# Modulation-weight transfers begun from the synchronisation engine's queue instead of GpSimd's

## What was changed

Store loads go to SP's queue, with twelve semaphores of their own. The wait for the tile to be free and the wait for the semaphore's earlier use are now SP's; in the model, SP's clock is first brought up to TensorE's. Other small loads stay on GpSimd.

```diff
@@ new_core @@
     co.s_par = [sem(f"s_par{i}") for i in range(12)]
-    co.npar = 0
+    co.s_mod = [sem(f"s_mod{i}") for i in range(12)]
+    co.npar = co.nmod = 0
@@ counts @@
     return (pe_mark(co), co.s_dv.mark(), co.s_ac.mark(), co.s_po.mark(),
-            tuple(s.mark() for s in co.s_par if s.n))
+            tuple(s.mark() for s in co.s_par + co.s_mod if s.n))
+def load_mod(co, out, in_, free):
+    s = co.s_mod[co.nmod % len(co.s_mod)]
+    co.nmod += 1
+    co.sp.wait_ge(free)
+    if s.n:
+        co.sp.wait_ge(s.mark())
+    co.sp.t = max(co.sp.t, co.pe.t)
+    return co.sp.dma_start(out, in_).then_inc(s, by=16)
@@ Store.load @@
         l, b, k = BLOCKS[co.taken + len(self.ready)]
-        co.po.wait_ge(free)
-        landed = load_small(co, tile[:, :], co.A["mod_w_2"][l][k * P:(k + 1) * P, b * D:(b + 1) * D])
+        landed = load_mod(co, tile[:, :], co.A["mod_w_2"][l][k * P:(k + 1) * P, b * D:(b + 1) * D], free)
```

## What the kernel has to compute

```python
def adaln(cond, mod_w, mod_b):
    return jnp.split(jax.nn.silu(cond) @ mod_w + mod_b, 6, axis=-1)

# second block, for each of its two layers l (D = 1024, mod_w[l] is 1024 x 6144)
sh_a, sc_a, g_a, sh_f, sc_f, g_f = [m[:, None, :] for m in adaln(c, mod_w[l], mod_b[l])]
csh_a, csc_a, cg_a, csh_f, csc_f, cg_f = adaln(c_ctx, mod_w[l], mod_b[l])
hx = modulate(rms_norm_2(x, norm_mix_g[l]), sh_a, sc_a)
...
x = x + g_a * (y_x @ w_out[l])
```

## Where the time went without the edit

| quantity | before |
|---|---|
| time, median of 3 (lowest to highest) | 2477.51 us (2477.03 to 2478.65) |
| profiled execution, its own time | 2477.56 us |
| its span | 2475.8 us |
| PE busy | 2444.4 us (99%) |
| DVE busy | 1642.2 us (66%) |
| ACT busy | 1269.5 us (51%) |
| POOL busy | 254.0 us (10%) |
| queue q1 (hardware), moved | 397.07 MB |
| queue q0 (software, GpSimd's), moved | 85.78 MB |
| mean granted clock of TensorE | 0.998 |

### Its profile

One profiled execution on the slowest core, in us unless ns is written; L12 is line 12 of the kernel. 1 busy time (PEld: TensorE's weight loads), 2 busy tenths in 40 slices (PEclk: granted clock), 3 DMA queues, 4 the chain that ended last, 5 costly groups with the idle time before them and its releaser, 6 DMA issues. The chain is left out here.

```text
span 2475.8 us, 40486 instructions
## 1 busy us (share of the span) xinstructions
PE 2444.4 (99%) x16365; PEld 2138.0 (86%) x16365; DVE 1642.2 (66%) x2431; ACT 1269.5 (51%) x1818; POOL 254.0 (10%) x346
## 2 busy tenths in 40 slices
PE   8999999999999999999999999999999999999999
PEld 8998978889989988977888988798899898766998
DVE  5556786775576566876776657786666656575555
ACT  4444645554444445454554555655556444564443
POOL 1000000111102000000111200220000100152000
PEclk9999999999999999999999999999999999999999
DMA  8755455759968645556656545664356656655654
GB/s 286 241 181 184 149 184 157 281 185 299 270 205 275 196 150 172 177 171 219 241 201 196 190 142 180 190 196 138 119 172 193 205 179 222 195 174 201 197 186 145
DMA packets 240523, 485.44 MB, mean 196 GB/s; under 512 B 17712, under 2 KB 38456, under 8 KB 240272
## 3 DMA queue, kind: packets, MB, share of 16 engines
q1 hardware_dynamic: 215664, 397.07, 50.2%
q0 software_dynamic: 24672, 85.78, 10.7%
HBM read 478.47 MB, written 10.07 MB: 197 GB/s over the span
## 5 line engine op out<-in xcount | busy, mean ns | idle before, releaser
L162 DVE TENSOR_TENSOR wlo<-raw,whi 128x1024 fp32r<-128x1024 f32 (+3 forms) x786 | 915.8, 1173 | 601.5 <-ACT whi L214 600.3
L214 ACT ACTIVATE whi<-raw 128x1024 fp32r<-128x1024 f32 (+3 forms) x786 | 794.5, 1018 | 693.4 <-PE bank L227 644.4
L227 PE MATMUL bank<-xh,whi 128*128 128x256 f32 x2208 | 625.7, 283 | 2.9 <-DVE xl L162 2.5
L227 PE MATMUL bank<-xl,whi 128*128 128x256 f32 x2208 | 620.1, 281 | 0.0
L227 PE MATMUL bank<-xh,wlo 128*128 128x256 f32 x2208 | 620.1, 281 | 0.0
L227 PEld LDWEIGHTS bank<-xh,whi 128*128 128x128 f32 x2208 | 417.0, 189 | 14.7 <-issue 7.5
L227 PEld LDWEIGHTS bank<-xl,whi 128*128 128x128 f32 x2208 | 417.0, 189 | 0.6
L227 PEld LDWEIGHTS bank<-xh,wlo 128*128 128x128 f32 x2208 | 417.0, 189 | 0.0
L227 PE MATMUL bank<-whi,xh 128*128 128x512 f32 (+2 forms) x616 | 246.4, 400 | 3.5 <-DVE xl L162 1.5
L227 PE MATMUL bank<-whi,xl 128*128 128x512 f32 (+2 forms) x616 | 239.1, 388 | 0.0
L227 PE MATMUL bank<-wlo,xh 128*128 128x512 f32 (+2 forms) x616 | 238.9, 388 | 0.0
(11 more groups left out here) (456 smaller groups left out, 3772.6 us busy)
## 6 DMA issues: line engine op xcount, KB each, us to landing
raw<-in_ffn_w_in SPq DMA_DIRECT2D x280, 512.0 KB, 4.4
raw<-in_ffn_w_out SPq DMA_DIRECT2D x154, 512.0 KB, 4.6
raw<-in_w_mix_in SPq DMA_DIRECT2D x112, 512.0 KB, 3.5
store<-in_mod_w POOLq DMA_DIRECT2D x46, 512.0 KB, 8.0
raw<-in_od_w_in SPq DMA_DIRECT2D x40, 512.0 KB, 4.5
stow<-in_mod_w POOLq DMA_DIRECT2D x29, 512.0 KB, 5.1
raw<-in_ffn_w_in SPq DMA_DIRECT2D x56, 256.0 KB, 2.8
raw<-in_w_branch SPq DMA_DIRECT2D x24, 512.0 KB, 3.7
```

The source lines that it names most:

```text
L162: return self.passed(out, self.e and self.e.tensor_tensor(out, a, b, op))
L214: return self.made(us, self.e and self.e.activation(out, a, f, **k))
L227: return self.made(n, self.e and self.e.matmul(out, lhs, rhs, **k))
```

## Forecast, written ahead of the run

The prediction took TensorE to bound the kernel. From 2477.5 us it subtracted 2 us of recovered idle time and added 4 us for refills, giving 2479.5 us, with a range of 2470 to 2490 us.

## Measured

The kernel now needs 1.0% more time.

The kernel takes 2503.43 us (median of 4 runs, 2499.85 to 2504.37) against 2477.62 us before (2477.03 to 2478.65): the ratio is 1.0101, with a 95% interval of 1.0088 to 1.0113. It is 25.8 us slower.

The account below looks back on a forecast made before the run.

Parts of the forecast that it names:

- the time that a late weight block needs: Second block's refills: 4.4 us to land, 1.0 and 1.2 us to split, up to about 2 us queued: 8.6 us.
- a lead of about 9 us: While SP is held at a store tile: three weight blocks stay staged, each lasting about 3.1 us.
- The 2 us: In SP's queue: a late weight block lands up to about 2 us later behind a modulation block.
- The price of a refill: Store refills with SP held: 0.1 us charged for each of some 40, adding 4 us.
- In-order engines behind a late split: At late splits: ScalarE, held there, also delays its evacuations; covered by the 0.1 us per refill.
- The gain of 2 us: Second refill stretch, modulation blocks loaded in bursts between GpSimd's work: 2 us of 7 us idle given back.
- the new order: Refill stretches: modulation steps fill most of 11.7 us idle, giving about 2470 us; chance of faster by over 0.2%: 0.23.

## Review

### Why the prediction was wrong

The main cause of the measured 25.8 us is the wait for a used store tile in the list of the engine that begins the weight transfers. A store tile holds a block of modulation weights and is free again when TensorE has used it. While SP stands at that wait, it can't begin the weight blocks that come behind it in its list. With the wait alone left on SP, and the modulation blocks begun by GpSimd or by ScalarE, the kernel took 2496.7 us both times, 18 to 19 us over the kernel before. Without the wait, in the same order of work, it took 2476.0 us with GpSimd beginning them and 2474.9 us with ScalarE. With wait and transfer moved three weight blocks later in SP's list it took 2474.7 us.

- **The step that failed is the time that a late weight block needs.** The prediction named the mechanism: a held SP leaves three weight blocks staged, a lead of about 9 us, and a late block needs 4.4 us to land, 2.2 us to be split and up to about 2 us more behind a modulation block, 8.6 us in all, so "that just fits". The lead was right: in the last steps TensorE had work for 9.2 us after SP came free. The need was 12.9 us. SP first began four modulation blocks (1.9 us), then the weight block took 8.6 us to land, 4.1 us over the median and not 2, and the split took 2.4 us. The 2 us had no row behind them. TensorE stood idle for the difference, 3.65 us.
- **The price of a refill was mis-sized with it.** It was put at 0.1 us for each of some 40 refills, 4 us in all. Measured in the traces were 26 us for the 46 loads in the second block, 0.6 us each on the mean but in a few large lumps: about 4 us between 1254 and 1327 us of the kernel before, 5 us more by 1680, 6 us more by 2187 and 13 us from 2251 on.
- **In-order engines behind a late split were named but hardly charged.** ScalarE and VectorE stood for over 7 us at a split (the two halves of which they make from each weight block) whose block had not landed, with the normalised activations behind it in their lists. That made the longest gap, 9.96 us, in which TensorE waited for those activations and not for weights.
- **The clock was left out.** The same 16365 matmuls were busy for 8.8 us longer. Before the 3.65 us gap the granted clock was 1.00, behind it 0.50, which is 1.2 GHz, and matmuls started 0.43 us apart instead of 0.23.
- **The gain of 2 us is not shown to be GpSimd's.** It was put on modulation blocks that GpSimd begins between its own work. The trace before has such a place: TensorE stood 3.99 us at 2272.8 us for rows that need a factor from GpSimd, which had begun blocks first. With the blocks on SP, three weight blocks later, that wait was 0.15 us, but TensorE then waited 2.51 us for activations. The two kernels in the new order in which GpSimd still began the second block's loads took 2.4 and 2.5 us less than the kernel before, the two in which it began none 3.6 and 3.3 us less. So most of the gain came without relieving GpSimd. What the new order alone gave can't be told from nothing (ratio 0.9994, 0.9985 to 1.0003).
- **The other explanations fell.** That the new order of work itself costs time was ruled out by the 2476.0 us above. That modulation blocks delay weights just by sharing their hardware queue was ruled out by 2474.7 us, with all of them still in that queue. Only together with the wait does the queue seem to add something: 2503.4 against 2496.7 us, with intervals that overlap slightly. Why is not shown. It is not seen in the last steps, where the weight block landed no sooner with the modulation blocks in GpSimd's queue (10.15 us) than behind them (8.64 us).

The two turns of the last steps were followed wait by wait, and they hold half of the loss. The lumps before them were not; that they are the wait's too rests on the kernels without it, which end no later than the kernel before.

The transfers themselves cost the same whoever begins them: the kernel took 2474.9 us with ScalarE beginning the blocks and 2476.0 us with GpSimd. The Trainium skill ("DMA: Bandwidth & Descriptors", "Issuing engines are not separate DMA queues") says that beginning transfers from several engines saves only the time to initiate them; these two times agree. But this case adds what stands in the list with the transfer: the wait in front of it, worth 20.7 us in SP's list between two kernels that are otherwise alike.

### What to carry to other kernels

An engine that begins prefetches should not wait for something that the consumer does at the same time: here the wait cut every prefetch behind it to the three blocks staged so far. Put a transfer that waits on recent use on another engine, or behind as many prefetches as the lead needs (three blocks here). When a lead is compared with a latency, compare it in the worst burst, where several blocks begin together, and add what in-order engines hold behind the late piece.

### What the runs showed of the hardware that was not expected

- Weight blocks begun together with four modulation blocks (2 MB) landed in 8.2 to 10.2 us instead of 4.5, whether those were in the same queue or in GpSimd's. The DMA engines were full meanwhile: a share of 1.00 at 376 GB/s in the one case, 0.95 at 363 GB/s in the other.
- The first block's modulation blocks landed in 8.0 us on the median when GpSimd began them, in 6.3 us from SP and 5.9 us from ScalarE. No kernel's time shows that difference.
- A gap of 3.65 us in TensorE was followed by a stretch at a granted clock of 0.50. Over the whole kernel slower matmuls were a third of the loss, 8.8 of 26.8 us.
